# The last norm of a hybrid decoder block: first half moved into the gate units, products on two engines, matmuls of a ones tile ahead of the last sums

### What is the reference?

```python
def rmsnorm(x, g):
    xf = x.astype(jnp.float32)
    y = xf * lax.rsqrt(jnp.mean(xf * xf, axis=-1, keepdims=True) + EPS)
    return (y * g.astype(jnp.float32)).astype(x.dtype)
...
        h = h + mix                      # gated linear attention and pooling, projected
        f = rmsnorm(h, ln_ffn[i])
        h = h + (jax.nn.silu(f @ w_ffn_gate[i]) * (f @ w_ffn_up[i])) @ w_ffn_down[i]
        e = rmsnorm(h, ln_ple[i])
        h = h + jax.nn.sigmoid(e @ w_ple_gate[i]) * (p[i].astype(h.dtype) @ w_ple_proj[i])
    return rmsnorm(h, ln_final)
```

### What was edited?

The first half's channel sums are issued inside gate unit 14 (ahead of its step k = 5) in place of behind it, and the spread of its row inside gate unit 15 (ahead of k = 3). Variance, root and reciprocal come ahead of VectorE's work on unit 14; ScalarE loads the tables for the root and for the sigmoid with one-element activations around it. ScalarE, not VectorE, copies the spread row from PSUM to SBUF. Of the first half's eight products VectorE makes four (from PSUM) and GpSimd four (from SBUF); of the second half's, VectorE six and GpSimd two. For the second half the spread is made twice, in two banks: one for VectorE, one for ScalarE's copy, which GpSimd reads. Fourteen matmuls of a 128x128 tile of ones stand between the last projection unit and the last sums; they write to a bank that the spread overwrites. The stores follow the order in which the tiles are expected.

```diff
--- before.py
+++ after.py
@@ -64,6 +64,7 @@
              (OFF_G + BW, 2)]
 NB = len(BLOCKS_IN)
 WARM = 12
+LAST_ONES = 14
 BLOCK_AT = [sum(KT * P * tiles for _, tiles in BLOCKS_IN[:b]) for b in range(NB + 1)]
 Z_OF = {2: Z_Q, 3: Z_U, 4: Z_U + 2, 7: Z_G, 8: Z_G + 2}
 
@@ -303,9 +304,9 @@
         gate_silu, gu_ready, gu_hi_ready, gu_lo_ready = (
             sem("gate_silu"), sem("gu_ready"), sem("gu_hi_ready"), sem("gu_lo_ready"))
         e_hi_done, e_lo_done, e_sq, e_sum = sem("e_hi_done"), sem("e_lo_done"), sem("e_sq"), sem("e_sum")
-        p_hi_done, p_lo_done, ple_sig, h_final, y_sq, y_sum, h_gained, y_first, y_second = (
+        p_hi_done, p_lo_done, ple_sig, h_final, y_sq, y_sum, h_gained, y_first, y_second, y_first_pool, y_second_pool, spread_copied = (
             sem("p_hi_done"), sem("p_lo_done"), sem("ple_sig"), sem("h_final"), sem("y_sq"), sem("y_sum"), sem("h_gained"),
-            sem("y_first"), sem("y_second"))
+            sem("y_first"), sem("y_second"), sem("y_first_pool"), sem("y_second_pool"), sem("spread_copied"))
 
         block = ctx.enter_context(nc.Block())
 
@@ -474,9 +475,12 @@
                     gate_load(b + 1)
                 sp.wait_ge(pp_lo_ready, b)
                 proj_load(b)
-            for c, normed in enumerate((y_first, y_second)):
-                for k in range(KT):
-                    sp.wait_ge(normed, k + 1)
+            for k in (0, 4, 1, 2, 5, 3, 6, 7):
+                sp.wait_ge(*((y_first, k + 1) if k < 4 else (y_first_pool, k - 3)))
+                sp.dma_start(out[k][:, both(0)], h[:, k, both(0)]).then_inc(out_stored, 16)
+            for c, normed in ((1, y_second),):
+                for k in (0, 1, 2, 3, 6, 4, 5, 7):
+                    sp.wait_ge(*((normed, k + 1) if k < 6 else (y_second_pool, k - 5)))
                     sp.dma_start(out[k][:, both(c)], h[:, k, both(c)]).then_inc(out_stored, 16)
             sp.wait_ge(out_stored, 16 * NC * KT)
 
@@ -618,11 +622,16 @@
             for b in range(1, 4):
                 gate_lo(b)
                 proj_lo(b)
-            pool.wait_ge(aux.drained, F_NORM4 + 2)
             pool.wait_ge(h_gained, 14)
-            for m in range(KT):
+            pool.wait_ge(spread_copied, 1)
+            for m in range(4, KT):
                 nc.gpsimd.tensor_tensor(h[:, m, both(0)], h[:, m, both(0)], rms_all[:, both(0)], ALU.mult
-                                        ).then_inc(y_first, 1)
+                                        ).then_inc(y_first_pool, 1)
+            pool.wait_ge(h_gained, 16)
+            pool.wait_ge(spread_copied, 2)
+            for m in range(6, KT):
+                nc.gpsimd.tensor_tensor(h[:, m, both(1)], h[:, m, both(1)], rms_all[:, both(1)], ALU.mult
+                                        ).then_inc(y_second_pool, 1)
 
 
         @block.scalar
@@ -641,7 +650,7 @@
                 hi_weights(s, n, KT * (P * BLOCKS_IN[b][1] if b < NB else BW), used)
 
             def root(norm, c):
-                act.wait_ge(aux.drained, (F_NORM1, F_NORM2, F_NORM3, F_NORM4)[norm] + 2 * c + 1)
+                act.wait_ge(aux.drained, (F_NORM1, F_NORM2, F_NORM3, F_NORM4 - c)[norm] + 2 * c + 1)
                 nc.scalar.activation(stat[:, 1, 4 * c:4 * c + 4], stat[:, 0, 4 * c:4 * c + 4], ACT.Sqrt
                                      ).then_inc(root_ready, 1)
 
@@ -931,13 +940,18 @@
                     proj_high(b, proj.filled, U_PLE + 8 * b)
                     if b < 3:
                         gate_high(b + 1, proj.filled, U_PLE + 8 * b - 2)
+                if pair == 7:
+                    nc.scalar.activation(stat[:, 2, 1:2], ones[:, 0:1], ACT.Sqrt)
+                    root(3, 0)
+                    nc.scalar.activation(stat[:, 2, 2:3], ones[:, 0:1], ACT.Sigmoid)
                 for n in ns:
+                    if n == 15:
+                        act.wait_ge(aux.filled, F_NORM4 + 2)
+                        nc.scalar.copy(rms_all[:, both(0)], aux.bank(F_NORM4 + 1)[:]).then_inc(spread_copied, 1)
                     act.wait_ge(proj.drained, U_PLE + pair_order(n, 0) + 1)
                     nc.scalar.activation(ple_t[:, n % 2, :], ple_t[:, n % 2, :], ACT.Sigmoid).then_inc(ple_sig, 1)
-                    if n == 14:
-                        root(3, 0)
                 if pair == 7:
-                    nc.scalar.activation(stat[:, 2, 0:1], stat[:, 0, 0:1], ACT.Sqrt)
+                    nc.scalar.activation(stat[:, 2, 3:4], ones[:, 0:1], ACT.Sqrt)
                 for n in ns:
                     m, c = ple_tile(n)
                     act.wait_ge(h_final, n + 1)
@@ -946,6 +960,8 @@
                     nc.scalar.activation(h[:, m, both(c)], h[:, m, both(c)], ACT.Copy, scale=gains[:, 3, m:m + 1]
                                          ).then_inc(h_gained, 1)
             root(3, 1)
+            act.wait_ge(aux.filled, F_NORM4 + NORM_FILLS + 1)
+            nc.scalar.copy(rms_all[:, both(1)], aux.bank(F_NORM4)[:]).then_inc(spread_copied, 1)
 
 
         @block.vector
@@ -1426,6 +1442,9 @@
 
             for pair in range(8):
                 ns = (2 * pair, 2 * pair + 1)
+                if pair == 7:
+                    norm_var(F_NORM4, 0)
+                    norm_diag(3, 0)
                 for n in ns:
                     if n == 1:
                         norm_diag(2, 1)
@@ -1436,10 +1455,11 @@
                     V.tensor_tensor(ple_t[:, n % 2, :], proj.bank(u)[:], rms_all[:, both(ple_tile(n)[1])], ALU.mult
                                     ).then_inc(proj.drained, 1)
                     if n == 14:
-                        norm_var(F_NORM4, 0)
-                        norm_diag(3, 0)
-                if pair == 7:
-                    norm_take(F_NORM4, 0)
+                        dve.wait_ge(spread_copied, 1)
+                        dve.wait_ge(h_gained, 14)
+                        for m in range(4):
+                            i = V.tensor_tensor(h[:, m, both(0)], h[:, m, both(0)], aux.bank(F_NORM4 + 1)[:], ALU.mult
+                                                ).then_inc(y_first, 1)
                 for n in ns:
                     m, c = ple_tile(n)
                     u = U_PLE + pair_order(n, 1)
@@ -1458,7 +1478,7 @@
             V.reciprocal(stat[:, 3, 4:8], stat[:, 1, 4:8]).then_inc(recip_ready, 1)
             dve.wait_ge(aux.filled, F_NORM4 + NORM_FILLS)
             dve.wait_ge(h_gained, 16)
-            for m in range(KT):
+            for m in range(6):
                 V.tensor_tensor(h[:, m, both(1)], h[:, m, both(1)], aux.bank(F_NORM4 + 3)[:], ALU.mult).then_inc(y_second, 1)
 
 
@@ -1760,6 +1780,14 @@
             pe.wait_ge(c_done, N_C)
 
 
+            def last_sums(k):
+                if k == 5:
+                    token_sums(F_NORM4, 0, (y_sum, 14))
+
+            def last_spread(k):
+                if k == 3:
+                    spread_rms(F_NORM4, 3, 0)
+
             for pair in range(8):
                 b, ns = pair // 2, (2 * pair, 2 * pair + 1)
                 s = b % 2
@@ -1768,17 +1796,19 @@
                     m, c = ple_tile(n)
                     u = U_PLE + pair_order(n, 0)
                     proj.claim(u)
-                    unit(u, g_hi[s], g_lo[s], BT, m % 2, e_hi, e_lo, c,
-                         ready=(lambda k: pe.wait_ge(e_lo_done, KT * n + k + 1)) if n < 2 else None)
+                    ready = None
+                    if n < 2:
+                        ready = lambda k: pe.wait_ge(e_lo_done, KT * n + k + 1)
+                    if n == 14:
+                        ready = last_sums
+                    if n == 15:
+                        ready = last_spread
+                    unit(u, g_hi[s], g_lo[s], BT, m % 2, e_hi, e_lo, c, ready=ready)
                     if n == 0:
                         token_sums(F_NORM3, 0, (e_sum, 8))
                     if n == 1:
                         spread_rms(F_NORM3, 2, 0)
                         token_sums(F_NORM3, 1, (e_sum, 16))
-                    if n == 14:
-                        token_sums(F_NORM4, 0, (y_sum, 14))
-                    if n == 15:
-                        spread_rms(F_NORM4, 3, 0)
                 pe.wait_ge(pp_lo_ready, b + 1)
                 if pair == 0:
                     pe.wait_ge(p_lo_done, PLE // P)
@@ -1790,8 +1820,11 @@
                 if pair == 0:
                     spread_rms(F_NORM3, 2, 1)
             f = F_NORM4 + 2
+            aux.claim(f + 1)
+            for _ in range(LAST_ONES):
+                M(aux.bank(f + 1)[:, 0:P], ones[:], ones[:], start=True, stop=True)
             pe.wait_ge(y_sum, 15)
-            aux.claim(f)
+            pe.wait_ge(aux.drained, F_NORM4)
             pe.wait_ge(y_sq, 16)
             for t in range(4):
                 cols = slice(t * P, (t + 1) * P)
@@ -1799,11 +1832,11 @@
                 i = M(aux.bank(f)[:, t:t + 1], squares[:, 1, cols], ones[:, 0:1], start=False, stop=True)
             i.then_inc(aux.filled, 1)
             pe.wait_ge(recip_ready, 8)
-            aux.claim(f + 1)
```

(9 more changed lines are left out.)

### Where does the old version spend its time?

One profiled execution on the slowest core, in us unless ns is written; L12 is line 12 of the kernel. 1 busy time (PEld: TensorE's weight loads), 2 busy tenths in 40 slices (PEclk: granted clock), 3 DMA queues, 4 the chain that ended last, 5 costly groups with the idle time before them and its releaser, 6 DMA issues.

```text
span 1177.3 us, 15073 instructions
## 1 busy us (share of the span) xinstructions
PE 1143.1 (97%) x5614; PEld 946.6 (80%) x5614; DVE 644.1 (55%) x747; ACT 405.5 (34%) x635; POOL 579.5 (49%) x373
## 2 busy tenths in 40 slices
PE   8999999998999989999999999999999999999995
PEld 6688999777888778888888888888888888778884
DVE  6656577538556954545454545454545454784434
ACT  7231112154333543333333333333333332473432
POOL 3111265323116775656565656565656565692203
PEclk9999998999999989999999999999999999999997
DMA  6211111004101111111111111111111110501003
GB/s 244 89 36 36 37 37 37 36 27 164 60 1 36 54 54 55 53 53 54 54 53 53 53 53 53 53 53 53 53 53 53 53 49 11 189 1 45 9 1 143
DMA packets 23364, 67.94 MB, mean 58 GB/s; under 512 B 2528, under 2 KB 3616, under 8 KB 21408
## 3 DMA queue, kind: packets, MB, share of 16 engines
q1 hardware_dynamic: 23328, 67.44, 16.1%
HBM read 63.24 MB, written 4.19 MB: 57 GB/s over the span
## 4 chain that ended last, share of the span: by engine, by line
PE 84%; DVE 6%; POOL 4%; issue 2%; ACT 1%; DMA 1%; SPq 0%; DVEq 0%; POOLq 0%; ACTq 0%
PE pb L1470 15%; PE pb L1472 15%; PE pb L1471 15%; PE pb L1688 11%; PE pb L1690 11%; PE pb L1689 11%; PE pb L1597 1%; DVE t_raw L1283 1%; POOL w_lo L488 1%; POOL sums L617 1%; PE pb L1581 1%; DVE sums L994 1%; POOL r_lo L557 1%; PE pb L1543 1%; DMA g_raw<-in_w_ple_gate_dram 1%
## 5 line engine op out<-in xcount | busy, mean ns | idle before, releaser
L488 POOL TENSOR_TENSOR w_lo<-w_raw,w_hi 128x2048 fp32r<-128x2048 f32 x11 | 54.4, 4941 | 187.5 <-ACT w_hi L634 187.5
L557 POOL TENSOR_TENSOR r_lo<-raw_b,r_hi 128x512 fp32r<-128x512 f32 x66 | 96.0, 1455 | 101.1 <-ACT r_hi L761 101.1
L1349 DVE TENSOR_TENSOR h<-h,pb 128x512 f32<-128x512 f32 x176 | 116.7, 681 | 51.2 <-PE pb L1472 50.0
L1688 PE MATMUL pb<-t_hi,r_hi 128*128 128x512 f32 x352 | 137.6, 391 | 0.0
L1690 PE MATMUL pb<-t_hi,r_lo 128*128 128x512 f32 x352 | 137.0, 389 | 0.0
L1689 PE MATMUL pb<-t_lo,r_hi 128*128 128x512 f32 x352 | 136.9, 389 | 0.0
L557 POOL TENSOR_TENSOR r_lo<-raw_a,r_hi 128x512 fp32r<-128x512 f32 x66 | 89.9, 1363 | 94.0 <-ACT r_hi L761 94.0
L1470 PE MATMUL pb<-gu_hi,r_hi 128*128 128x512 f32 x320 | 124.5, 389 | 0.0
L1471 PE MATMUL pb<-gu_lo,r_hi 128*128 128x512 f32 x320 | 124.5, 389 | 0.0
L1472 PE MATMUL pb<-gu_hi,r_lo 128*128 128x512 f32 x320 | 124.5, 389 | 0.0
L761 ACT CAST r_hi<-raw_b 128x512 fp32r<-128x512 f32 x66 | 41.0, 621 | 203.3 <-POOL raw_b L575 143.5
(11 more groups left out here) (215 smaller groups left out, 2642.2 us busy)
## 6 DMA issues: line engine op xcount, KB each, us to landing
raw_d<-in_w_ffn_down_dram SPq DMA_DIRECT2D x22, 512.0 KB, 3.4
w_raw<-in_w_in_dram SPq DMA_DIRECT2D x7, 1024.0 KB, 4.9
raw_a<-in_w_ffn_gate_dram SPq DMA_DIRECT2D x11, 512.0 KB, 3.4
raw_b<-in_w_ffn_gate_dram SPq DMA_DIRECT2D x11, 512.0 KB, 4.5
raw_a<-in_w_ffn_up_dram SPq DMA_DIRECT2D x11, 512.0 KB, 3.7
raw_b<-in_w_ffn_up_dram SPq DMA_DIRECT2D x11, 512.0 KB, 4.6
h<-in_x_t_dram SPq DMA_DIRECT2D x16, 256.0 KB, 6.2
w_raw<-in_w_out_dram SPq DMA_DIRECT2D x4, 1024.0 KB, 5.7
```

The source lines that it names most:

```text
L488: nc.gpsimd.tensor_tensor(w_lo[s][:, 0:size], w_raw[s][:, 0:size], w_hi[s][:, 0:size].bitcast(F32), ALU.subtract).then_inc(w_lo_ready[s], 1)
L557: nc.gpsimd.tensor_tensor(r_lo[q % RING][:].rearrange("p (k n) -> p k n", k=kts), src, r_hi[q % RING][:].bitcast(F32).rearrange("p (k n) - ...
L1349: V.tensor_tensor(h[:, m, both(c)], h[:, m, both(c)], aux.bank(F_DOWN + n)[:], ALU.add).then_inc(aux.drained, 1)
L1688: M(bank[:], wh[:, k, :], x_h[:, k, :], start=start and k == 0, stop=False, skip_group_check=True)
```

### What were the times without the change?

| | before |
|---|---|
| median of 3 runs | 1177.21 us (1176.41 to 1178.97) |
| the profiled execution's own time | 1179.51 us |
| its span | 1177.3 us |
| PE busy | 1143.1 us (97%) |
| DVE busy | 644.1 us (55%) |
| ACT busy | 405.5 us (34%) |
| POOL busy | 579.5 us (49%) |
| mean granted TensorE clock | 0.984 |

### What was expected?

TensorE sets the pace until the last projection matmul, then a chain of dependent small steps with GpSimd's products beside it. Savings of 1.2 + 1.7 + 0.9 + 0.4 = 4.2 us gave 1173.0 us, range 1171.2 to 1175.0.

### Did it help?

The edit hardly moved the run time (-0.35%).

The changed kernel took 1174.86 us, the median of 20 runs (1172.51 to 1178.91). The kernel before, run 20 times beside it, took 1179.6 us (1176.41 to 1182.52). The ratio is 0.9965 with a 95% interval of 0.9956 to 0.9974: faster by 0.35%, or 4.1 us of 1179.6. The two medians by themselves lie 4.7 us apart (0.9960, inside the interval).

A forecast was written before the change was run, and what follows sets the result against it.

The forecast's parts named there:

- 1.2 (earlier start): Before the last sums: additions end 1.9 us sooner, of which waiting for the fourteen ones matmuls gives back 0.7.
- 1.7 (sums): Last channel sums: sixteen small records at full clock, 0.12 us each instead of 0.215, cost 1.7 us less.
- 0.9 (spread): First spread of the second half's row: at full clock it costs 0.9 us less.
- 0.4 (products on two engines): Second half's products: VectorE's six done near 1169.4, GpSimd's two near 1170.2; 0.4 us in the sum.
- Earlier first half: Before the last sums: GpSimd's first-half products end sooner, so VectorE's last addition ends near 1161.3, 1.9 us less.
- The ones tile holds the clock through the sums: TensorE's 4.5 us idle before the last sums: fourteen matmuls fill it, 3.1 to 3.6 us at full clock.
- the clock then stays at 1.00 to the end: After the ones tile: full clock makes sums 1.7 us and first spread 0.9 us cheaper.
- The split of the last eight products: Second half: six products on VectorE, two on GpSimd waiting for second spread and copy; said to give little.
- stays 2.8 us: End of kernel: the time from last product to end was to remain 2.8 us, stores needing 5.1 us anyway.

The follow-up runs named there:

- run 20: Not a label but part of "run 20 times": the kernel before, unaltered, timed 20 times beside the changed kernel; median 1179.6 us.

### Why the prediction came near in its difference and was wrong in its level

**Main cause.** The changed kernel is 0.35% faster (ratio 0.9965, 0.9956 to 0.9974), 4.1 us, because the stretch from the last projection matmul to the end (the tail) got shorter: from 18.55 to 14.32 us in the profiled executions. 1.57 us of it is an earlier start of the last sums, 1.73 us is the sums and 0.91 the spread of the row at the granted clock of 1.00 in place of 0.50. That is how one pair of traces divides; how the timed gain divides is less sure (see below).

**The sum came out near by luck in part.** A fall of 4.2 us was forecast, from 1.2 (earlier start) + 1.7 (sums) + 0.9 (spread) + 0.4 (products on two engines); measured were 1.57 + 1.73 + 0.91 + 0.02 = 4.23. The first term was 0.37 too small and the last 0.38 too large, and the two errors cancel. The 1.7 doesn't come out of the forecast's own rates either: sixteen records at 0.215 and at 0.12 us differ by 1.5.

**The level was wrong.** Forecast were 1173.0 us and a range up to 1175.0. The median of 20 runs was 1174.86, inside by 0.14 only; 9 of the 20 lay above 1175.0, from 1176.21 to 1178.91, and both traces of the changed kernel are of executions below 1174. The step that failed is the first number of the sum: 4.2 us were taken off 1177.21 us, a median of three runs (1176.41 to 1178.97), while the profiled execution itself had taken 1179.51. Over 20 runs the kernel before took 1179.6 us, 2.4 more. 1179.6 times 0.9965 is 1175.5, beyond the range. With single runs scattering over 6 us, the level needed a wider range than the difference did.

**Earlier first half: the mechanism right, at 2.2 us instead of 1.9.** That GpSimd's products stretch VectorE's work and so delay the last sums held. Beside them the three last additions on two SBUF tiles took 1.73, 1.05 and 1.75 us, after the change 0.79, 0.69 and 0.68, 2.4 us less in all; the forecast named only the two long ones. With all eight first-half products given back to GpSimd, still from the early row, the addition took 1.75 again, and the sums began 3.60 us after the last projection in place of 2.96. With the earlier first half but no ones tile the sums could start at 2.31 to 2.33 us, against 4.53 before. That kernel alone took 0.9965 and, on another chip, 0.9969 of the time before.

The Trainium skill, "SBUF — State Buffer", section "Who interferes with whom", has VectorE and GpSimd exclude each other, for a whole instruction, when VectorE reads two SBUF inputs and GpSimd reads SBUF. By that rule, the trace agrees: 1.73 us is 0.69 and a wait of 1.04, within one GpSimd product of 1.41; and VectorE's four products with one operand in PSUM ran beside GpSimd's at 0.62 us each.

**The ones tile holds the clock through the sums: right in its five traces.** In the five traces with the ones tile (the changed kernel twice, two kernels with other shares of the products, the kernel before with the tile alone) the sums took 1.88 to 1.99 us; in the three without it 3.61, 3.58 and 2.47. It gives back 0.63 to 0.65 us by holding the sums up (2.96 against 2.31 to 2.33), where 0.7 was forecast; the sums started 2.96 us after the last projection and not at the 3.3 of the forecast.

**That the clock then stays at 1.00 to the end: true in some executions only.** The first spread took 1.19 us in both traces of the changed kernel. With only the second half's products moved, and the same work on TensorE up to the spread, it took 2.12 us; with the first half's products on GpSimd 2.12, with the ones tile alone 1.83. So the 0.9 us was counted as sure and is a matter of when the clock is set.

**The split of the last eight products: forecast 0.4, measured 0.** The products ended 0.76 us sooner after the first (4.11 against 4.87), but from the first product to the end it was 7.62 us with the split, 7.64 before and 7.57 with all eight on VectorE. Eight stores of 256 KB at 407 GB/s, the rate from 1166 to 1168, need 5.15 us. Stretches of the stores, kernel before and kernel after (window, length, PE, PEld, DVE, ACT, POOL busy, PEclk, DMA share, GB/s):
```profile
1170.40:1176.40 6.00, 0.00 (x0) 0.00 (x0) 4.13 (x7) 0.00 (x0) 0.00 (x0) 0.50 0.90 349
...
1164.40:1170.20 5.80, 0.00 (x0) 0.00 (x0) 2.76 (x5) 0.56 (x1) 2.49 (x2) 0.79 0.93 360
```
The DMA engines were nearly full in both, so the stores were the limit already before. The step of the prediction that failed here is that the time from the last product to the end "stays 2.8 us": it grew from 2.77 (1177.3 - 1174.53) to 3.51 us (1171.1 - 1167.59), and that took back what the split saved, although the prediction itself had the stores at 5.1 us "anyway". Where the clock was low the split cost time: GpSimd's two products then wait for a second slow spread (8.03 and 8.05 us without the ones tile, 8.76 with the first half on GpSimd, against 7.57 with all eight on VectorE, where the spread was slow too).

**The two causes don't add up.** All else of the change without the ones tile was worth 0.31 to 0.35% in the timed runs, the ones tile alone 0.24%, both 0.35 to 0.40%. One part of that is seen in the traces: the ones tile hands back 0.65 us once the sums are ready early. How the rest of the timed gain divides stays open: in the traces the kernel without the ones tile had a tail 1.3 and 2.4 us longer than the changed one, in the timed medians of one chip it was 0.7 us slower with overlapping intervals. So the ones tile is shown to help the kernel before (0.24%, 0.13 to 0.34), and not shown to help on top of the rest.

### What carries over to other kernels?

Where a chain of small TensorE steps follows dense work, first bring forward what can end before it, and share the work that runs at the same time so that VectorE doesn't read two SBUF tiles beside GpSimd; VectorE reading one operand from PSUM is such a choice. In these traces matmuls without use in an idle stretch kept the clock for what came right behind them; give them a length that ends when the operand is ready. A split over two engines in front of a saturated store queue brings nothing, and a forecast of a time needs as many runs of the kernel before as its range is narrow.

### What did the runs show that was not expected?

- The same TensorE work met a different clock. Up to the last spread the changed kernel and the one with all second-half products on VectorE give TensorE the same instructions; in the first the clock was 1.00 until after 1166, in the second it fell between 1162 and 1163, in a pause of 0.7 us after 5.0 us of the ones tile and the sums (1156.74 to 1161.71). The Trainium skill, "TensorE: Matmul & The Clock Gate", section "What's actually happening", says that the gate watches activity on a rhythm of its own, which does not start with the kernel, so that the moment of a change varies. By that rule, the traces agree.
- After 2.3 us without work the clock fell in both executions without the ones tile, but the sums began at the lower clock in one and met it halfway in the other.
- VectorE's products with one PSUM operand cost GpSimd nothing either: four GpSimd products beside them took 5.05 us (1.26 each), while eight beside VectorE's additions took 11.22 to 11.30 (1.40 to 1.41 each). The two of the four that ran beside VectorE took as long as the two after it, 2.5 us a pair.
- The end of the last projection matmul lay between 1156.48 and 1159.77 us in eight traces, 3.3 us apart, nearly as much as the effect under study, while the last pair before it took 15.40 to 15.41 us in all eight; the tail of the changed kernel repeated to 0.02 us. The differences go with the place of the lower clock earlier in the kernel. In the four that ended first (1156.48 to 1156.96) the granted clock was 0.66 from 20 to 30 us and 1.00 from 30 to 40, and 1.00 from 1000 to 1030. The kernel before and the one with the ones tile alone (1158.75 and 1158.57) had 0.83 to 0.84 in both of the first stretches; the kernel without the ones tile (1158.19) had 0.94 from 1000 to 1030; the one with the first half on GpSimd, the last of all (1159.77), had both, 0.83 and 0.89. That the clock is the cause is not shown. Stretch from 30 to 40 us, before and after:
```profile
30.00:40.00 10.00, 7.46 (x25) 0.84 0.00 1
...
30.00:40.00 10.00, 8.69 (x37) 1.00 0.00 1
```
